# Fourier matrix tiles in eleven slots, eight of them in the short convolution's rows, loaded ahead of the transform

## The chip, the cores and the metric

The kernel runs on the 8 cores of one Trainium2 chip. Each core computes one of the eight samples of the batch with the same program, and no data passes between cores. The metric is the device time of the slowest core, in microseconds (us). A core has five engines with instruction streams of their own: PE (TensorE, matrix products), DVE (VectorE), ACT (ScalarE), POOL (GpSimd) and SP (SyncE, which here only issues DMAs). The streams meet in semaphores. An engine that waits for a semaphore does nothing that stands behind that wait in its own stream.

## The reference

Two layers of a diffusion backbone over 2048 latent tokens and 256 context tokens, 1024 channels. One combined input projection feeds four parallel mixers; the one that matters here is the Fourier mixer, with 256 channels in 4 groups of 64:

```python
xg = z[..., OFF_F:OFF_P].astype(jnp.float32).reshape(b, n, FOURIER_GROUPS, FOURIER_GROUP)
xfour = jnp.fft.fft2(xg, axes=(1, 3), norm="ortho").real.astype(z.dtype).reshape(b, n, FOURIER_WIDTH)
o_f = xfour @ w_br_f
```

The other three are attention with rotated queries and keys, a gated short convolution (`gb * dwconv3(gc * xs)`) and centred pooling. Their gated sum is projected, added to the stream, and a gated convolutional MLP follows. In the second (last) layer the context tokens only give keys and values.

## The kernel before

The stream of a core stands in SBUF with channels on the partitions and tokens along the row: tile 0 is the 256 context tokens, tiles 1 to 4 are 512 latent tokens each. Every engine's program is written out by hand in the order in which it runs; `up(...)` marks what an instruction finishes, `at(...)` waits for that, `free(...)` waits until the readers of a buffer are done. `plan()` runs through the kernel once and hands out buffer slots in turn: `Slots(n)` is a pool of n slots, `add` gives a name the next slot, and `prior` keeps who held it before.

A layer begins with the norm and the modulation of all five tiles. PE then computes keys, values and the Fourier mixer's input for each tile (`kvf`, tiles 0 to 4). For the latent tiles `k_head` on DVE rotates the keys with cosines and sines (`krope`, two slots, loaded by SP for tiles 1 to 4 in turn). In layer 0 PE also multiplies, between these steps, blocks of the modulation weights (`wmod`, 1 MB in HBM, written to SBUF as 512 KB), which POOL loads into a ring of four slots that also carries the input projection (`win`) and the MLP's weights.

Then comes the transform over the tokens, as matrix products. PE first transforms along the channels (`xl`, eight steps, after DVE has set a padding column to zero behind the last `k_head`); ACT copies the results to `xcl`. The transform proper runs over `kt` = 0, 1 (two halves of the output) and `i` = 0 to 7. For each (kt, i) there is one matrix tile `dft`, 128 x 2 x 512 bf16 or 256 KB, and PE makes four products of 128 x 512 with it. Two short products with `alt` close each `kt`, and 18 tiny ones (`fn`) the whole. Layer 0 has ahead of it the same for the context tokens, with two tiles of 128 KB (`dftc`). So layer 0 uses 18 tiles and layer 1 uses 16. All are loaded by SP from HBM, into three slots in the buffer `mreg`, which later holds the attention's exponentials. SP issues the first three tiles early; each later one waits until PE has finished the tile that held its slot.

After the transform PE projects the short convolution's inputs (`sp`, written by ACT to rows 0 to 2 of the buffer `big`; DVE uses rows 3 to 5), then pooling, queries, attention and the gates follow.

`big` has eight rows of 2306 columns. At the start of the kernel it is the landing place of the input `x`, which PE transposes (`xt`); in the layers' first phase rows 0 and 1 hold norm results and then `xcl`, and rows 6 and 7 the Fourier mixer's input. At a layer's end it holds the MLP's hidden rows, last read by the product `dp` of the last group.

Of the kernel before, what the change touches and what calls it, by code (L numbers as in the profile page):

```python
# [403 lines left out]
def plan():  # L404

    ro = Slots(1)
    ring, tf, rs, tb, mh, wd = Slots(4), Slots(2), Slots(2), Slots(2), Slots(6), Slots(6)
    wb, wo, sq, kr = Slots(2), Slots(1), Slots(2), Slots(2)

    def gates(l, c, ti):  # L410
        rs.add(("acc", l, c, ti))
        for i in range(4):
            tb.add(("gt", l, c, ti, i))
            if i:
                tf.add(("t2", l, c, ti, i))

    def norm2(l, ti):
        for k in range(8):
            sq.add(("sq", l, 1, ti, k))
        rs.add(("rstd", l, 1, ti))  # L420

    def head(what, l, j, ti):
        h = (what, l, j, ti)
        tb.add(("hsq", h))
        tb.add(("y", h))
        rs.add(("hr", h))
        tf.add(("t1", h))
        if ti > 0:
            kr.add(("krope", l, ti))
            tf.add(("t2", h))  # L430

    def first_half(h):
        tf.add(("qc", h))
        tb.add(("hsq", h))
        tb.add(("y", h))

    def second_half(h):
        if h[3] > 0:
            tf.add(("t1", h))
            tf.add(("t2", h))  # L440
        rs.add(("hr", h))

    def quotient(l, ci):
        tf.add(("num", l, ci, 0))
        tf.add(("num", l, ci, 1))
        rs.add(("den", l, ci))

    for blk in range(8):
        ring.add(("wmod", 0, blk))
    for l in range(DEPTH):  # L450
        ring.add(("win", l, 0))
        ring.add(("win", l, 1))
        if l == 0:
            for blk in range(8, 24):
                ring.add(("wmod", 0, blk), ahead=blk % 2)
        for ti in range(5):
            head("k", l, 0, ti)
        for seg in segs_of(l):
            for kt, i in dft_steps(seg):
                mh.add(("dft", l, seg, kt, i), 2, "m")  # L460
            if seg == "lat":
                for kt in range(2):
                    for k in range(2):
                        tf.add(("fb", l, kt, k))
        for i in range(2, 8):
            ring.add(("win", l, i), to=i % 2 if l == 0 and i < 6 else None)
        for ti in range(1, 5):
            ro.add(("rope", l, ti))
        first_half(("q", l, 0, 1))
        second_half(("q", l, 0, 1))  # L470
        for ci, (ti, j, kts) in enumerate(chunks_of(l)):
            for blk in mods_in(l, ci):
                ring.add(("wmod", l + 1, blk), ahead=blk % 2)
            for ki in range(len(kts)):
                mh.add(("p", l, pairs_of(l).index((ci, ki))), 2, "m")
            if ci:
                quotient(l, ci - 1)
                if side_head(l, ci - 1):
                    second_half(side_head(l, ci - 1))
            if next_head(l, ci):  # L480
                first_half(next_head(l, ci))
                second_half(next_head(l, ci))
            if side_head(l, ci):
                first_half(side_head(l, ci))
        quotient(l, len(chunks_of(l)) - 1)
        for i in range(8, 24):
            ring.add(("win", l, i))
        for c in range(8):
            wb.add(("wbr", l, c))
            if c % 2:  # L490
                wo.add(("wout", l, c))
        for c in range(6):
            for ti in gate_tiles(l):
                gates(l, c, ti)
        order = pair_tiles(l)
        for n, ti in enumerate(order):
            gates(l, 6, ti)
            gates(l, 7, ti)
            if n:
                norm2(l, order[n - 1])  # L500
        norm2(l, order[-1])
        for j in range(NFF):
            ring.add(("wup", l, j))
            wd.add(("wdn", l, j), to=DOWN_SLOT[j])
    return ring, tf, rs, tb, mh, wd, ro, wb, wo, sq, kr


def build_once(first):
# [24 lines left out]
    with contextlib.ExitStack() as es:  # L533
# [30 lines left out]
        def signal(name):  # L564
            s = es.enter_context(nc.semaphore(name))
            sems[s.name] = s
            return s
# [11 lines left out]
        rot_done, sum_done = (signal(n) for n in ("rot_done", "sum_done"))  # L579

        ring_in = [signal(f"ring_in{i}") for i in range(4)]
        mh_in = [signal(f"mh_in{i}") for i in range(3)]
        wdn_in = [signal(f"wdn_in{i}") for i in range(6)]
        x_in = [signal(f"x_in{i}") for i in range(2)]
        out_in = [signal(f"out_in{i}") for i in range(2)]
        cb_in, sm_in, idf_in, bdpm_in = (signal(n) for n in ("cb_in", "sm_in", "idf_in", "bdpm_in"))
        wbr_in = [signal(f"wbr_in{i}") for i in range(2)]
        krope_in = [signal(f"krope_in{i}") for i in range(2)]
        wout_in, band_in, rope_in = signal("wout_in"), signal("band_in"), signal("rope_in")

        ringp, tfp, rsp, tbp, mhp, wdp, rop, wbp, wop, sqp, krp = plan()

        def ring_at(name):
            return ring[:, ringp.slot[name], :]
# [13 lines left out]
        def mh2_at(name):  # L608
            i = mhp.slot[name]
            return mreg[:, i:i + 2, :]  # L610
# [33 lines left out]
        hTf = hT[:, :, :].rearrange("p a b -> p (a b)").bitcast(F32)  # L644
        ost = hTf[:, 0:8192].rearrange("p (z s d) -> p z s d", z=2, s=4)
        pflat = pbuf[:, :, :].rearrange("p a b -> p (a b)").bitcast(F32)

        def rstd1_at(ti):
            return pflat[:, cols(ti)]
# [67 lines left out]
        def tensor_program(e):  # L717
# [130 lines left out]
            for l in range(DEPTH):  # L848
# [18 lines left out]
                if l < DEPTH - 1:  # L867
                    for t in range(2):
                        bk = claim("xc", l, t)
                        pe.wait_ge(at("fx", l, 0, 0), at("fx", l, 1, 0))  # L870
                        for k in range(2):
                            ins = mm(bk[:, k * 256:(k + 1) * 256],
                                     [(big[:, 6 + k, t * 128:(t + 1) * 128], cbs(CB_BDCS, 256))])
                        ins.then_inc(*up(acc_done, ("xc", l, t)))
                    bks = [claim("fo", l, k, 0) for k in range(2)]
                    for i in range(2):
                        d = mh2_at(("dft", l, "ctx", 0, i))
                        pe.wait_ge(at("dft", l, "ctx", 0, i), at("xcs", l, i))
                        for k in range(2):
                            ins = mm(bks[k][:, 0:256], [(xcs[:, i, k, 0, :], d[:, 0, 0:256]), (xcs[:, i, k, 1, :], d[:, 1, 0:256])],  # L880
                                     i == 0, i == 1)
                            if i == 1 or k == 1:
                                ins.then_inc(*up(acc_done, *([("fo", l, k, 0)] if i == 1 else []),
                                                 frees=[("dft", l, "ctx", 0, i)] if k == 1 else []))
# [21 lines left out]
                for kt in range(2):  # L906
                    bka = [claim("fa", l, kt, k) for k in range(2)]
                    bkb = [claim("fs", l, kt, k) for k in range(2)]
                    for i in range(8):
                        n = ("dft", l, "lat", kt, i)  # L910
                        d = mh2_at(n)
                        pe.wait_ge(at(*n), at("xcl", l, i))
                        for k in range(2):
                            mm(bka[k][:, :], [(xcl[:, i, k, 0, :], d[:, 0, :])], i == 0, False)
                            ins = mm(bkb[k][:, :], [(xcl[:, i, k, 1, :], d[:, 1, :])], i == 0, i == 7)
                            if i == 7 or k == 1:
                                ins.then_inc(*up(acc_done, *([("fs", l, kt, k)] if i == 7 else []), frees=[n] if k == 1 else []))
# [920 lines left out]
        def sync_program(e):  # L1838
# [6 lines left out]

            def dft(l, seg, kt, i):
                n = ("dft", l, seg, kt, i)
                sp.wait_ge(free(*mhp.prior[n]))
                if seg == "ctx":
                    e.dma_start(out=mh2_at(n)[:, :, 0:256], in_=dftc_d[i]).then_inc(*up(mh_in[mhp.slot[n] // 2], n, step=16))  # L1850
                else:
                    e.dma_start(out=mh2_at(n), in_=dftl_d[kt, i]).then_inc(*up(mh_in[mhp.slot[n] // 2], n, step=16))

            e.dma_start(out=cbt[:, 0:CB_BAND], in_=cb_d[:, 0:CB_BAND]).then_inc(*up(cb_in, ("cb",), step=16))
            e.dma_start(out=smalls[:, :], in_=smalls_d[:, :]).then_inc(*up(sm_in, ("smalls",), step=16))
# [9 lines left out]
            for l in range(DEPTH):  # L1865
                if l:
                    sp.wait_ge(free(("rope", l - 1, 4)), at("ob", l - 1, 7, 4, 7))
                krope(l, 1)
                krope(l, 2)
                if l:  # L1870
                    sp.wait_ge(at("dp", l - 1, len(GROUPS) - 1, 4, 7))
                steps = [(seg, kt, i) for seg in segs_of(l) for kt, i in dft_steps(seg)]
                for st in steps[:3]:
                    dft(l, *st)
                krope(l, 3)
                krope(l, 4)
                for st in steps[3:]:
                    dft(l, *st)
                sp.wait_ge(free(("krope", l, 3), ("krope", l, 4)))
                e.dma_start(out=cbt[:, CB_BAND:NCB], in_=cb_d[:, CB_BAND:NCB]).then_inc(*up(band_in, ("band", l), step=16))  # L1880
# [58 lines left out]
```

## Time and profile before

| | us |
|---|---|
| median of 3 runs | 3223.67 |
| lowest and highest of these | 2927.33, 3261.54 |
| the profiled execution's own time | 2926.55 |
| its span on the slowest core (core 1) | 2924.9 |
| spans of the eight cores | 2913.1 to 2924.9 |
| PE busy in that span | 2697.5 (92%) |
| DVE, ACT and POOL busy | 1830.0, 1459.0, 469.3 |

The span runs from a core's first to its last instruction; 1.6 us of the profiled execution lie around it. PE is the engine with the most work by far, so what counts is where PE stands idle, or works at a lower clock, and for whom.

### The profile page before, as it was taken

The page shows a single profiled execution, that of the slowest core. Times are in us where ns is not written, and L with a number is a line of the kernel's source. Part 1 is how long each engine was busy: PE and PEld are TensorE (multiplying, and loading weights), DVE is VectorE, ACT ScalarE, POOL GpSimd, SP SyncE. Part 2 cuts the span into 40 slices and gives each one's busy share as a digit, 9 for nine tenths or more (in the row PEclk, how much of TensorE's full clock was granted, in tenths as well). Part 3 has the DMA queues.
Part 4 walks back from the last instruction along what each step waited for, and adds up shares of the span by engine and source line. Part 5 has one row for each costly group of instructions (what it writes and reads, how often), then busy time and mean ns, then how long its engine had stood idle before and what let it go on. Part 6 is the DMA issues. An engine that isn't in the chain of part 4 may idle for free.

```text
span 2924.9 us, 44270 instructions; the slowest of 8 cores (2913.1 to 2924.9 us)
## 1 busy us (share of the span) xinstructions
PE 2697.5 (92%) x14156; PEld 1217.9 (42%) x14156; DVE 1830.0 (63%) x2473; ACT 1459.0 (50%) x2128; POOL 469.3 (16%) x507
## 2 busy tenths in 40 slices
PE   3788999989999899999987889999999989999996
PEld 3445333244545345555443342222444434444443
DVE  0524565555546688888896135555444568888897
ACT  5725999922224653333238259999222265333235
POOL 0101111133433200000000001111444330000000
PEclk8999999999999999999998999999999999999998
DMA  9553232021211220222100300001122122122202
GB/s 219 99 116 58 49 61 48 15 45 27 39 27 27 44 44 15 44 42 39 31 8 19 92 16 4 4 4 24 37 46 46 27 37 44 19 40 44 44 15 116
DMA packets 44158, 129.86 MB, mean 44 GB/s; under 512 B 4384, under 2 KB 5536, under 8 KB 43936
## 3 DMA queue, kind: packets, MB, share of 16 engines
q0 software_dynamic: 31264, 94.52, 18.6%
q1 hardware_dynamic: 12672, 32.50, 3.4%
q8 instruction: 124, 2.03, 0.3%
q14 instruction: 98, 0.80, 0.1%
HBM read 213.12 MB, written 8.39 MB: 76 GB/s over the span
## 4 chain that ended last, share of the span: by engine, by line
PE 78%; DVE 7%; ACT 7%; DMA 4%; issue 3%; POOL 1%; DVEq 0%; ACTq 0%; SPq 0%; POOLq 0%
PE ps L737 77%; ACT mreg L1258 2%; DMA big<-x 2%; DMA mreg<-dftl 2%; DVE rs L1547 1%; ACT hT L1149 1%; ACT hT L1128 1%; ACT hT L1275 1%; DVE tb L1507 1%; DVE tf L1540 0%; PE ps L825 0%; DVE big L1596 0%; ACT L1132 0%; PE ps L1102 0%; ACT mreg L1128 0%
## 5 line engine op out<-in xcount | busy, mean ns | idle before, releaser
L737 PE MATMUL ps<-hT,ring 128*128 128x512 bf16 (+1 forms) x6416 | 1424.7, 371 | 23.9 <-ACT hT L1275 7.4
L737 PEld LDWEIGHTS ps<-hT,ring 128*128 128x128 bf16 x6416 | 629.1, 98 | 719.4 <-issue 52.3
L1258 ACT ACTIVATE mreg<-ps 128x1024 bf16<-128x1024 f32 (+1 forms) x584 | 552.5, 1035 | 41.1 <-PE ps L737 37.5
L1268 ACT ACTIVATE tb<-ps 128x512 bf16<-128x512 f32 (+1 forms) x288 | 164.3, 572 | 486.1 <-PE ps L737 469.8
L1161 ACT ACTIVATE pbuf<-ps 128x512 bf16<-128x512 f32 (+1 forms) x396 | 219.8, 569 | 368.8 <-PE ps L737 293.7
L737 PE MATMUL ps<-mreg,VA 128*128 128x512 bf16 (+1 forms) x1168 | 354.7, 386 | 8.4 <-DVE tf L1540 8.0
L1424 DVE SCALAR_TENSOR_TENSOR latT<-ps,vecs,latT 128x512 f32<-128x512 f32 x384 | 281.4, 746 | 84.8 <-PE ps L737 84.4
L1586 DVE TENSOR_TENSOR tf<-ps,tb 128x512 f32<-128x512 f32 (+1 forms) x216 | 142.8, 661 | 279.8 <-ACT tb L1268 113.3
L737 PE MATMUL ps<-big,KTt 64*128 64x512 bf16 (+1 forms) x1168 | 229.3, 387 | 36.5 <-ACT mreg L1258 28.9
L737 PE MATMUL ps<-big,mreg 128*128 128x512 bf16 (+1 forms) x864 | 228.6, 373 | 23.6 <-DVE big L1660 23.1
L1764 POOL TENSOR_TENSOR rs<-rs,tf 128x512 f32<-128x512 f32 (+1 forms) x144 | 173.5, 1205 | 387.8 <-DVE tf L1586 386.7
L1298 ACT ACTIVATE big<-big 128x1280 bf16<-128x1280 bf16 (+1 forms) x88 | 97.7, 1110 | 252.5 <-DVE big L1654 252.4
L737 PE MATMUL ps<-big,VA 128*128 128x512 bf16 (+1 forms) x720 | 197.0, 366 | 0.2 <-DVE big L1660 0.2
L1577 DVE SCALAR_TENSOR_TENSOR latT<-ps,vecs,latT 128x512 f32<-128x512 f32 x256 | 171.8, 741 | 0.2 <-PE ps L737 0.2
L737 PEld LDWEIGHTS ps<-big,KTt 64*128 64x128 bf16 x1168 | 61.1, 93 | 261.5 <-issue 260.3
L737 PE MATMUL ps<-big,cbt 128*128 128x512 bf16 (+1 forms) x608 | 161.0, 369 | 0.8 <-DVE tf L1540 0.8
L1540 DVE COPY tf<-ps 128x512 f32<-128x512 f32 (+1 forms) x72 | 44.3, 656 | 146.8 <-PE ps L737 146.7
L737 PEld LDWEIGHTS ps<-big,mreg 128*128 128x128 bf16 x864 | 85.2, 99 | 119.1 <-issue 29.1
L737 PEld LDWEIGHTS ps<-mreg,VA 128*128 128x128 bf16 x1168 | 66.7, 97 | 142.0 <-issue 141.2
L1649 DVE SCALAR_TENSOR_TENSOR big<-pbuf,smalls_sb,big 128x1281 bf16<-128x1281 bf16 (+1 forms) x88 | 118.8, 1350 | 7.7
L1161 ACT ACTIVATE big<-ps 128x512 bf16<-128x512 f32 (+3 forms) x145 | 70.7, 539 | 105.0 <-PE ps L737 65.1
L1649 DVE SCALAR_TENSOR_TENSOR KTt<-pbuf,smalls_sb,KTt 128x1281 bf16<-128x1281 bf16 (+1 forms) x88 | 118.6, 1348 | 4.6
(119 smaller groups left out, 2607.1 us busy)
## 6 DMA issues: line engine op xcount, KB each, us to landing
ring<-wmod POOLq DMA_DIRECT2D x48, 512.0 KB, 6.4
ring<-win POOLq DMA_DIRECT2D x48, 512.0 KB, 7.1
ring<-wup POOLq DMA_DIRECT2D x44, 512.0 KB, 5.3
big<-x SPq DMA_DIRECT2D x4, 2048.0 KB, 20.1
mreg<-dftl SPq DMA_DIRECT2D x32, 256.0 KB, 3.1
out<-hT SPq DMA_DIRECT2D x4, 2048.0 KB, 7.8
mreg<-wdn POOLq DMA_DIRECT2D x24, 256.0 KB, 6.1
cbt<-wbr POOLq DMA_DIRECT2D x16, 320.0 KB, 8.2
```

The lines of the kernel that those rows point to most:

```text
L737: ins = e.matmul(out, a, b, start=start and i == 0, stop=stop and i == n - 1)
L1128: e.activation(out=sq_at(n, W), in_=resid(ti, k), func=AF.Square).then_inc(*up(sq_done, n))
L1161: e.activation(out=out, in_=in_, func=AF.Identity, **kw).then_inc(*up(evac_done, name, frees=[pname]))
L1258: e.activation(out=mh2_at(n)[:, :, 0:W], in_=ps[:, b0:b0 + 2, 0:W], func=AF.Exp, scale=0.125).then_inc(*up(exp_done, n, frees=[("s", l, pi ...
L1268: e.activation(out=tb_at(n, CW[ti]), in_=bank("g", l, c, ti, i)[:, 0:CW[ti]], func=AF.Sigmoid).then_inc(*up(gate_done, n, frees=[("g", l, ...
L1298: e.activation(out=hid(j)[:, c], in_=hid(j)[:, c], func=AF.Silu).then_inc(*up(silu_done, ("sl", l, j, p)))
L1424: e.scalar_tensor_tensor(r, bank("dp", l, g, ti, dch)[:, 0:CW[ti]], vecs[:, l, 0 if ti else 1, 5, dch:dch + 1], r, ALU.mult, ALU.add).then ...
L1540: e.tensor_copy(num[hh], bank("av", l, ci, hh)[:, 0:W]).then_inc(*up(quot_done, ("num", l, ci, hh), frees=[("av", l, ci, hh)]))
L1577: e.scalar_tensor_tensor(r, bank("ob", l, c, ti, dch)[:, 0:CW[ti]], vecs[:, l, s, 2, dch:dch + 1], r, ALU.mult, ALU.add).then_inc(*up(res_ ...
L1586: e.tensor_tensor(out, bank("bo", l, c, ti, i)[:, 0:W], tb_at(("gt", l, c, ti, i), W), ALU.mult).then_inc(*up(mul_done, ("gb", l, c, ti, i ...
L1649: e.scalar_tensor_tensor(dst[:, a1:b], u[:, a1 - 1:b - 1], smalls[:, o:o + 1], dst[:, a1:b], ALU.mult, ALU.add).then_inc(*up(conv_done, (" ...
L1764: e.tensor_tensor(acc, acc, t2, ALU.add).then_inc(*up(sum_done, ("ga", l, c, ti, i), frees=[("t2", l, c, ti, i)]))
```

## The change

The matrix tiles get a pool of their own with eleven slots in place of three in `mreg`. Slots 0 to 2 are the places in `mreg`; slots 3 to 10 are two tiles in each of rows 2 to 5 of `big`, columns 0 to 2047. Each slot has a semaphore of its own. SP issues the rotary tiles 1, 2 and 3 first, then waits until the rows of `big` are free (in layer 0 the last transpose of `x`, in layer 1 the last product of the MLP, for which it waited before too), then issues eleven matrix tiles in a row, then rotary tile 4, then the remaining matrix tiles (seven in layer 0, five in layer 1), each as its slot comes free. PE reads the tiles from the new places; its products and their order are the same.

```diff
-    wb, wo, sq, kr = Slots(2), Slots(1), Slots(2), Slots(2)
+    wb, wo, sq, kr, df = Slots(2), Slots(1), Slots(2), Slots(2), Slots(11)
...
-                mh.add(("dft", l, seg, kt, i), 2, "m")
+                df.add(("dft", l, seg, kt, i))
...
+        def dft_at(name):
+            i = dfp.slot[name]
+            if i < 3:
+                return mreg[:, 2 * i:2 * i + 2, :]
+            o = 1024 * ((i - 3) % 2)
+            return big[:, 2 + (i - 3) // 2, o:o + 1024].rearrange("p (a b) -> p a b", a=2)
...
             def dft(l, seg, kt, i):
                 n = ("dft", l, seg, kt, i)
-                sp.wait_ge(free(*mhp.prior[n]))
+                sp.wait_ge(free(*dfp.prior[n]))
...
-                krope(l, 1)
-                krope(l, 2)
-                if l:
-                    sp.wait_ge(at("dp", l - 1, len(GROUPS) - 1, 4, 7))
+                for ti in (1, 2, 3):
+                    krope(l, ti)
+                sp.wait_ge(at("dp", l - 1, len(GROUPS) - 1, 4, 7) if l else at("xt", 4, 7))
                 steps = [(seg, kt, i) for seg in segs_of(l) for kt, i in dft_steps(seg)]
-                for st in steps[:3]:
+                for st in steps[:11]:
                     dft(l, *st)
-                krope(l, 3)
                 krope(l, 4)
-                for st in steps[3:]:
+                for st in steps[11:]:
                     dft(l, *st)
```

In SP's order of layer 0 (`cbt<-rope` is a rotary tile, `dftc` and `dftl` are matrix tiles, `acc_done` counts PE's finished products and `head_done` DVE's key steps) this stood before:

```order
L1844 DMA cbt<-rope 128x1024 x2
L1850 DMA mreg<-dftc 128x2x256 x2
L1852 DMA mreg<-dftl 128x1024
L1844 DMA cbt<-rope 128x1024 [waits head_done] x2
L1852 DMA mreg<-dftl 128x1024 [waits acc_done] x15
L1880 DMA cbt<-cb 128x2560 [waits head_done]
```

and this stands now:

```order
7 L1851 DMA cbt<-rope 128x1024 x2
8 L1851 DMA cbt<-rope 128x1024 [waits head_done]
9 L1857 DMA mreg<-dftc 128x2x256 [waits acc_done]
10 L1857 DMA mreg<-dftc 128x2x256
11 L1859 DMA mreg<-dftl 128x1024
12 L1859 DMA big<-dftl 128x1024 x8
13 L1851 DMA cbt<-rope 128x1024 [waits head_done]
14 L1859 DMA mreg<-dftl 128x1024 [waits acc_done] x3
15 L1859 DMA big<-dftl 128x1024 [waits acc_done] x4
```

Eleven tiles follow one another with one wait ahead of them, rotary tile 4 stands behind them, and seven instead of fifteen latent tiles are left that wait for PE one by one.

SP's order of layer 1 before:

```order
15 L1844 DMA cbt<-rope 128x1024 [waits head_done,acc_done]
16 L1844 DMA cbt<-rope 128x1024
17 L1852 DMA mreg<-dftl 128x1024 [waits acc_done]
18 L1852 DMA mreg<-dftl 128x1024 x2
19 L1844 DMA cbt<-rope 128x1024 [waits head_done] x2
20 L1852 DMA mreg<-dftl 128x1024 [waits acc_done] x13
```

and now:

```order
20 L1851 DMA cbt<-rope 128x1024
21 L1851 DMA cbt<-rope 128x1024 [waits head_done]
22 L1859 DMA big<-dftl 128x1024 [waits acc_done]
23 L1859 DMA big<-dftl 128x1024 x3
24 L1859 DMA mreg<-dftl 128x1024 x3
25 L1859 DMA big<-dftl 128x1024 x4
26 L1851 DMA cbt<-rope 128x1024 [waits head_done]
27 L1859 DMA big<-dftl 128x1024 [waits acc_done] x4
28 L1859 DMA mreg<-dftl 128x1024 [waits acc_done]
```

Here too the wait of SP's row 17 moves behind a third rotary tile, eleven tiles go out behind it, and five of sixteen are left that wait for PE.

## Rows read from the trace of the kernel before

**Rows 1.** The page's chain that ended last, by line, whole span.

```profile
PE ps L737 77%; ACT mreg L1258 2%; DMA big<-x 2%; DMA mreg<-dftl 2%; DVE rs L1547 1%; ACT hT L1149 1%; ACT hT L1128 1%; ACT hT L1275 1%; DVE tb L1507 1%; DVE tf L1540 0%; PE ps L825 0%; DVE big L1596 0%; ACT L1132 0%; PE ps L1102 0%; ACT mreg L1128 0%
```

**Rows 2.** Waits of PE in the two transforms (us in total, times, longest).

```profile
PE ps L737 <- DMA mreg<-dftl: 9.6, 8, 4.8
...
PE ps L737 <- DMA mreg<-dftl: 11.0, 7, 6.4
```

**Rows 3.** Stretches: us, busy of PE, PEld, DVE, ACT, POOL, clock, DMA, GB/s.

```profile
143.16:173.63 30.47, 20.64 (x88) 6.88 (x86) 3.30 (x6) 3.26 (x7) 0.00 (x0) 0.83 0.70 189
1623.51:1655.34 31.83, 20.79 (x89) 7.08 (x87) 3.30 (x6) 3.26 (x7) 0.00 (x0) 0.84 0.72 181
...
173.63:199.70 26.07, 26.07 (x163) 13.39 (x163) 2.44 (x8) 7.72 (x14) 1.59 (x3) 0.93 0.34 61
```

**Rows 4.** PE's timeline (start, us): layer 0's closing products, layer 1's projection.

```profile
160.90 0.60 PE L737 MATMUL ps<-cbt,big 1*128 1x512 bf16 x2
...
172.32 1.38 PE L737 MATMUL ps<-cbt,big 1*128 1x512 bf16 x20
...
1655.34 14.85 PE L737 MATMUL ps<-hT,ring 128*128 128x512 bf16 x68
```

**Rows 5.** The chain in order of time (start, us, what), in and behind both transforms.

```profile
139.22 12.68 DMA mreg<-dftl
...
171.36 28.28 PE ps L737 x176
...
1625.48 10.27 DMA mreg<-dftl
...
1653.07 70.12 PE ps L737 x536
```

**Rows 6.** Matrix tile loads at 144.3, 1580.3 and 1626.3 us, with landing.

```profile
L1852 SPq DMA_DIRECT2D mreg<-dftl x1: 327/327/327, 144.3 to 144.3; - x1
...
DMA to landing us min/median/max: 9.3/9.3/9.3
...
L1852 SPq DMA_DIRECT2D mreg<-dftl x3: 328/431/433, 1580.3 to 1581.1; - x3
...
DMA to landing us min/median/max: 2.6/2.9/3.5
...
L1852 SPq DMA_DIRECT2D mreg<-dftl x1: 1156/1156/1156, 1626.3 to 1626.3; - x1
...
DMA to landing us min/median/max: 9.8/9.8/9.8
```

**Rows 7.** POOL's ring loads at 78.4 and 1618.3 us, with landing.

```profile
L1690 POOL DMA_DIRECT2D ring<-wmod x2: 533/536/538, 78.4 to 78.9; - x2
...
DMA to landing us min/median/max: 6.2/7.2/8.2
...
L1690 POOL DMA_DIRECT2D ring<-win x4: 548/563/573, 1618.3 to 1619.9; - x4
...
DMA to landing us min/median/max: 7.6/11.6/15.6
```

**Rows 8.** POOL's load at 105.4 us; PE's use of it, and the wait after.

```profile
L1690 POOL DMA_DIRECT2D ring<-wmod x1: 568/568/568, 105.4 to 105.4; - x1
...
DMA to landing us min/median/max: 6.7/6.7/6.7
...
114.47 0.54 PE L737 MATMUL ps<-scb,ring 128*128 128x2 bf16 x16
...
124.82 0.38 PE L737 MATMUL ps<-tb,cbt 128*128 128x512 bf16 x1 [2.43 <-ACT tb L1156]
```

**Rows 9.** Rotary tile 4 of layer 0: issue and landing; DVE's first use.

```profile
L1844 SPq DMA_DIRECT2D cbt<-rope x1: 328/328/328, 115.6 to 115.6; - x1
...
DMA to landing us min/median/max: 4.0/4.0/4.0
...
133.25 0.69 DVE L1392 TENSOR_TENSOR tf<-tb,cbt 128x512 f32<-128x512 bf16 x1 [0.17 <-DVE tb L1386]
```

More of the change, by code:

```diff
@@ L504, in plan @@
             wd.add(("wdn", l, j), to=DOWN_SLOT[j])
-    return ring, tf, rs, tb, mh, wd, ro, wb, wo, sq, kr
+    return ring, tf, rs, tb, mh, wd, ro, wb, wo, sq, kr, df
 def build_once(first):
@@ L581, in build_once @@
         ring_in = [signal(f"ring_in{i}") for i in range(4)]
-        mh_in = [signal(f"mh_in{i}") for i in range(3)]
         wdn_in = [signal(f"wdn_in{i}") for i in range(6)]
@@ L587, in build_once @@
         wbr_in = [signal(f"wbr_in{i}") for i in range(2)]
+        dft_in = [signal(f"dft_in{i}") for i in range(11)]
         krope_in = [signal(f"krope_in{i}") for i in range(2)]
         wout_in, band_in, rope_in = signal("wout_in"), signal("band_in"), signal("rope_in")
-        ringp, tfp, rsp, tbp, mhp, wdp, rop, wbp, wop, sqp, krp = plan()
+        ringp, tfp, rsp, tbp, mhp, wdp, rop, wbp, wop, sqp, krp, dfp = plan()
         def ring_at(name):
@@ L876, in tensor_program @@
                     for i in range(2):
-                        d = mh2_at(("dft", l, "ctx", 0, i))
+                        d = dft_at(("dft", l, "ctx", 0, i))
                         pe.wait_ge(at("dft", l, "ctx", 0, i), at("xcs", l, i))
@@ L910, in tensor_program @@
                         n = ("dft", l, "lat", kt, i)
-                        d = mh2_at(n)
+                        d = dft_at(n)
                         pe.wait_ge(at(*n), at("xcl", l, i))
@@ L1847, in dft @@
                 n = ("dft", l, seg, kt, i)
-                sp.wait_ge(free(*mhp.prior[n]))
+                sp.wait_ge(free(*dfp.prior[n]))
                 if seg == "ctx":
-                    e.dma_start(out=mh2_at(n)[:, :, 0:256], in_=dftc_d[i]).then_inc(*up(mh_in[mhp.slot[n] // 2], n, step=16))
+                    e.dma_start(out=dft_at(n)[:, :, 0:256], in_=dftc_d[i]).then_inc(*up(dft_in[dfp.slot[n]], n, step=16))
                 else:
-                    e.dma_start(out=mh2_at(n), in_=dftl_d[kt, i]).then_inc(*up(mh_in[mhp.slot[n] // 2], n, step=16))
+                    e.dma_start(out=dft_at(n), in_=dftl_d[kt, i]).then_inc(*up(dft_in[dfp.slot[n]], n, step=16))
             e.dma_start(out=cbt[:, 0:CB_BAND], in_=cb_d[:, 0:CB_BAND]).then_inc(*up(cb_in, ("cb",), step=16))
```

## The prediction

> **What bounds the kernel now.** I began with the chain that ended last, by line: PE's products make up 77% of it, and the loads of the matrix tiles 2% [rows 1]. A share of 2% of 2925 us is a hint and no price, so I went to the two places. PE's waits in the two transforms come to 9.6 us and 11.0 us, all on matrix tiles [rows 2]. That is still not the loss. The stretches last 30.47 us and 31.83 us, and PE's granted clock in them is 0.83 and 0.84 of 2.4 GHz [rows 3]: between its waits PE works in part at 1.2 GHz. Time lost to the clock is about (1 - 0.83) x 30.47 = 5.2 us and (1 - 0.84) x 31.83 = 5.1 us. The reader is to see that a wait of a few us costs PE twice, once idle and once slow afterwards.
>
> What a transform takes without waits can be built from rows. PE's 68 products of 128 x 512 behind the second transform take 14.85 us, the last one's 0.4 us of latency included [rows 4], so one follows the next every 0.216 us. A transform has 64: 13.8 us. The closing products add 0.53 (the row of 0.60 without its overlap) and 1.31 us (the row of 1.38) [rows 4]: 15.66 us in all. So 30.47 - 15.66 = 14.8 us are lost in layer 0 and 31.83 - 15.66 = 16.2 us in layer 1. Waits plus clock give the same (9.6 + 5.2 and 11.0 + 5.1), and I trust the figure for that.
>
> Both losses lie on the path. The chain goes through the tile loads and from them straight into 28.28 us of PE's products in layer 0 and 70.12 us in layer 1 [rows 5], with nothing between that waits for another engine. What starts earlier there ends earlier.
>
> **Part 1, the tiles that are loaded ahead.** SP will issue eleven tiles some 38 us ahead of layer 0's transform (the rotary tile 3 ahead of them goes out at 104) and 43 us ahead of layer 1's (1580.3 against 1623.51 [rows 3, 6]). Three tiles that went out alone 0.4 us apart landed 2.6 to 3.5 us later, thus 0.9 us apart [rows 6]; ten tiles' worth of bytes (two of the eleven in layer 0 are of half size) need about 10 us. All eleven are there when PE comes. In layer 0 these are two context tiles and nine latent ones, in layer 1 eleven latent ones.
>
> **Part 2, the tiles that are still loaded on the fly**, seven and five. Their requests start when PE frees the first slots, as now, and meet POOL's loads of the projection's weights, as now: four loads go out from 1618.3 to 1619.9 us and the last lands at 1635.5 [rows 7]. Undisturbed, PE comes to latent tile n at the transform's start + 0.864 n (four products), + 0.53 from the second half on. Layer 1: the tile requested at 1625.48 lands at 1635.75 [rows 5] and becomes tile 12, wanted at 1634.4: PE waits 1.5 us. Tile 13, requested at 1626.3, lands at 1636.1 [rows 6], wanted at 1636.8 after that wait; tiles 14 and 15 follow at 0.9 us on an empty queue, in time. Layer 0: the tile requested at 139.22 lands at 151.9 [rows 5], wanted as tile 10 at 152.3; the one requested at 144.3 lands at 153.5 [rows 6], wanted at 153.2: 0.5 us with the semaphore. The rest follow at 0.9. Left of the losses: 14.8 - 0.5 = 14.3 us and 16.2 - 1.5 = 14.7 us are won.
>
> **Part 3, the clock behind the transform.** Layer 0's projection starts on the low clock that the last waits leave: 26.07 us at 0.93 [rows 3], some 1.8 us lost. Without waits PE comes to it at full clock, and these 1.8 us are won too. Layer 1's 68 products show no such loss.
>
> **Part 4, what the burst disturbs.** In layer 0 it goes out from 104.5 to about 109 us, and POOL's load of a modulation block starts at 105.4, lands at 112.1 and is used by PE at 114.47 [rows 8]: 2.4 us of slack. Two loads of POOL alone land 2.0 us + 0.5 us of issue = 2.5 us apart; four that met matrix tiles land (1635.5 - 1625.9) / 3 = 3.2 us apart [rows 7]. By that nearest row the block comes 0.7 us later: no wait. The far bound is that all ten tiles' bytes pass first: 9 us later, PE waits 6.6 us, of which the next wait of PE on ACT, 2.43 us [rows 8], may give back a part. I take 0 and keep 6.6 for the range. A gain is excluded: of that stretch nothing is removed, and the three tiles that leave the queue at the kernel's start stood there behind the last load of `x`, so PE waited for nothing behind them.
>
> The Trainium skill (DMA: Bandwidth & Descriptors, Queues, rings and completion order) says that each DMA engine takes turns between the queues that have work, a packet at a time. By that rule a long backlog in SP's queue takes no more than its turn from POOL's load, and the sum is the one below; the 3.2 us against 2.5 us agree, though no row shows eleven tiles in the queue at once.
>
> Rotary tile 4 now stands behind the eleven on SP's queue. It waits for DVE until 115.6 as before, lands 4.0 us later, and DVE uses it at 133.25 [rows 9]: 13.6 us of slack, against at most 9 us. Cost 0. In layer 1 no load of POOL runs during the burst. The first rotary tiles and the loads of `x` keep their place ahead of the tiles, and PE's, ACT's, DVE's and POOL's orders don't change.
>
> **Sum.** 14.3 + 14.7 + 1.8 = 30.8 us. 2926.55 - 30.8 = 2895.8, so **2896 us**. This is made against the profiled execution, whose time lies within 1 us of the lowest of the three runs shown (2927.33); the median shown, 3223.67, is 10% above both, and I forecast an execution like the profiled one, 1.05% faster.
>
> **Rivals.**
> 1. *The late tiles set the pace.* If each of the tiles still loaded on the fly takes the 3.2 us of a load beside POOL's, and not 0.9, tile 15 of layer 1 lands at 1635.75 + 3 x 3.2 = 1645.4, wanted at 1638.5, and the last of layer 0 at 151.9 + 5 x 3.2 = 167.9, wanted at 156.7: 18.1 us of waits in place of 2.0. The gain is 30.8 - 16.1 = 14.7 us, **2912 us**. For it speaks that a deeper queue brings no more bandwidth; against it that POOL's loads end at 1635.5 [rows 7].
> 2. *The time is given back.* The transform gets shorter, but something that doesn't hang on it sets the projection's end: **2926 us**. Against it stands the chain [rows 5]; only the projection's weights could do it, and in layer 1 the last of the four loads lands at 1635.5 [rows 7], while the projection would begin at 1640.7.
> 3. *Slower: rotary tile 4.* DVE handles the keys of tile 4 and behind them, in its order, sets the padding that PE waits for ahead of `xl`. Each us that rotary tile 4 lands after 133.25 [rows 9] is a us of PE. To eat the whole gain it has to land at 164, which is (164 - 119.6) / 10 = 4.4 us for each tile ahead of it; at 5.5 us the kernel takes **2938 us**. The rows show 0.9 alone and 3.2 in a crowd: at 3.2 it would land at 151.6, 18 us late, and the time would be 2914.
>
> On this third one the skill's same page (Anatomy of one DMA) gives a price per DMA of 2.0 us plus bytes / 436e3, an estimate of 2.6 us for 256 KB. Were ten such prices to be paid one after another, the tile would come 12 us late and the time be 2908; the spacing of 0.9 us [rows 6] speaks against that reading.
>
> **How the numbers follow.** My forecast, with its bounds (6.6 us of part 4 against, the 2.0 us of part 2 for) and the few us by which the slowest core changes from one execution to another (the cores' spans reach from 2913.1 to 2924.9), has 0.75 and spans 2887 to 2906. The late tiles have 0.12, the time given back 0.07, slower than before 0.04, something better than my bounds 0.02. The range reaches to the late tiles: **2887 to 2914**. A difference of 2% is 58.5 us, about what a measurement of this kernel can tell from no change; the whole loss in both transforms is 33 us with the clock behind them. So faster by over 2% has 0.02, within 2% has 0.95, slower by over 2% has 0.03.
>
> **What would show it.** The stretch from the first latent product to the projection should fall to about 16.2 us in layer 0 and 17.2 us in layer 1, at a granted clock near 1.0; waits on `dftl` should sum to about 2 us, all on tiles 11 and later. The projection behind layer 0's transform should take 24.3 us in place of 26.07. PE should start layer 0's transform at 143.2 as now, and layer 1's at 1623.5 - 16.1 = 1607.4. I am wrong if PE waits for modulation blocks between 114 and 136 us, if DVE waits for rotary tile 4, or if waits on `dftl` stay above 10 us.

## The result, and the profile after

The changed kernel takes 2900.51 us in the median of all 7 runs (lowest 2897.93) against 2949.59 (lowest 2924.77) of the kernel before beside it. The ratio is 0.9897, with a 95% interval of 0.9874 to 0.992: 1.0% faster, clear of no change. Both kernels have executions that lie several per cent higher, in which the cores of one die show a lower granted clock; the ratio, and all that follows, leaves them out.

The list of the cores (span and mean granted clock, the changed kernel) shows first that the slowest core is another one: core 2, and no longer core 1, on which the forecast was worked out. Which core it is changes between executions of one kernel: in the four of the changed kernel that the ratio counts it is core 2, 5, 5 and 4.

```profile
core 1: 2894.8 us, clock 0.978
core 2: 2898.2 us, clock 0.975
```

In the page's chain by line (whole span, core 2) the matrix tiles, 2% in [rows 1], are at 0%, and POOL's modulation blocks (`ring<-wmod`) have come in:

```profile
PE ps L744 78%; ACT mreg L1265 2%; DMA big<-x 2%; DVE rs L1554 1%; ACT hT L1156 1%; ACT hT L1135 1%; DVE big L1603 1%; DVE tb L1514 1%; ACT hT L1282 0%; PE ps L832 0%; DVE tf L1547 0%; ACT L1139 0%; PE ps L1109 0%; DMA mreg<-dftl 0%; DMA ring<-wmod 0%
```

The stretches that answer to [rows 3], on core 1 of the changed kernel (us; busy us and instructions of PE, PEld, DVE, ACT, POOL; granted clock; DMA share; GB/s):

```profile
141.06:159.62 18.56, 16.25 (x88) 6.86 (x87) 3.30 (x6) 3.27 (x7) 0.00 (x0) 1.00 0.85 194
1607.28:1624.88 17.60, 16.24 (x89) 6.84 (x87) 3.30 (x6) 3.15 (x7) 0.00 (x0) 1.00 0.83 191
```

On core 1 the transforms took 30.47 and 31.83 us at a clock of 0.83 and 0.84; now they take 18.56 and 17.60 at 1.00. PE's waits in them on this core, 9.6 and 11.0 us in [rows 2], are

```profile
PE ps L744 <- DMA mreg<-dftl: 2.3, 2, 1.4
...
PE ps L744 <- DMA big<-dftl: 1.4, 2, 1.1
```

Where the time went is best seen as a mean over the eight cores, each stage measured in each core's trace between the same instructions: the key phase from the end of the last transpose of `x` to the first latent product, the transform from there to the end of its closing products, the rest to the first scores of attention. All in us; "control" is a second profiled execution of the changed kernel, below.

| stage (mean of 8 cores) | before | after | control |
|---|---|---|---|
| start to last transpose | 74.1 | 74.2 | 73.2 |
| key phase, layer 0 | 66.4 | 67.6 | 66.7 |
| transform, layer 0 | 30.7 | 17.6 | 17.4 |
| to the scores, layer 0 | 89.9 | 89.7 | 89.8 |
| scores to layer 1's transform | 1357.1 | 1357.0 | 1357.1 |
| transform, layer 1 | 29.8 | 17.3 | 18.0 |
| to the scores, layer 1 | 79.0 | 79.0 | 79.1 |
| rest | 1190.9 | 1191.1 | 1191.2 |
| span | 2917.8 | 2893.3 | 2892.3 |

Nothing was given back behind the transforms. The one stage that got longer is the key phase. There, on core 2, POOL's block that was asked for at 108.8 us needs 11.2 us (a block took 6.7 in [rows 8]), and rotary tile 4, behind the eleven tiles on SP's queue, needs 16.1 (4.0 in [rows 9]):

```profile
L1697 POOL DMA_DIRECT2D ring<-wmod x1: 531/531/531, 108.8 to 108.8; - x1
...
DMA to landing us min/median/max: 11.2/11.2/11.2
...
L1851 SPq DMA_DIRECT2D cbt<-rope x1: 328/328/328, 116.5 to 116.5; - x1
...
DMA to landing us min/median/max: 16.1/16.1/16.1
```

The rotary tile is there at 132.6, in time for DVE at 136.3. The blocks are not: this one comes at 120.0, and the next, asked for at 117.8, needs 9.8 us and comes at 127.6. PE's timeline on core 2 (start, us, instruction, idle before):

```profile
117.44 1.95 PE L744 MATMUL ps<-ring,hT 128*128 128x128 bf16 x32
120.16 0.54 PE L744 MATMUL ps<-scb,ring 128*128 128x2 bf16 x16 [0.77 <-DMA ring<-wmod]
...
126.60 0.38 PE L744 MATMUL ps<-tb,cbt 128*128 128x512 bf16 x1 [0.55 <-DVE tb L1393]
127.74 0.56 PE L744 MATMUL ps<-scb,ring 128*128 128x2 bf16 x16 [0.76 <-DMA ring<-wmod]
128.17 3.57 PE L744 MATMUL ps<-hT,ring 128*128 128x512 bf16 x8
131.53 3.08 PE L744 MATMUL ps<-ring,hT 128*128 128x128 bf16 x32
```

Two waits of 0.8 us are all that the wait list shows for these blocks. But behind the second, which follows idle time that was there anyway, the 32 products that take 1.95 us at 117.44 take 3.08 at 131.53, at low clock. Core 2's key phase is 69.7 us, 2.1 above the mean and 3.3 above the mean of the kernel before. Its stretches (columns as in [rows 3]), first the whole key phase before and after, then the low clock within the last:

```profile
72.54:138.19 65.65, 52.07 (x512) 32.10 (x510) 40.36 (x86) 51.89 (x100) 11.90 (x17) 0.92 0.56 101
...
76.47:146.19 69.72, 53.89 (x512) 33.51 (x510) 40.34 (x86) 51.86 (x100) 11.94 (x17) 0.90 0.67 128
...
127.10:133.90 6.80, 6.16 (x47) 3.98 (x48) 1.77 (x5) 1.76 (x3) 1.78 (x2) 0.50 1.01 224
```

Past 100 us, every core of the kernel before has one such stretch of 3.4 us at 0.5 in its key phase. So have six cores of the changed kernel, with a key phase of 66.5 to 67.3 us; cores 2 and 4, with 69.7 and 69.3, have 6.8 us of it. Core 0 waits for blocks as long as core 2 does (1.5 us) and has no more than the 3.4, so the length of the waits alone does not decide it.

### The profile page after: what moved, and what is told of

It reads as the page before. It is cut to its first block, busy times and chain, and to the rows that moved or that the text cites. A ratio compares the mean times of both kernels' runs of the same rounds, so it can differ in the third digit from the quotient of the medians.

```text
span 2898.2 us, 44255 instructions; the slowest of 8 cores (2889.3 to 2898.2 us)
## 1 busy us (share of the span) xinstructions
PE 2687.4 (93%) x14156; PEld 1219.0 (42%) x14156; DVE 1829.7 (63%) x2473; ACT 1457.5 (50%) x2128; POOL 469.8 (16%) x507
## 4 chain that ended last, share of the span: by engine, by line
PE 79%; DVE 7%; ACT 6%; issue 3%; DMA 3%; POOL 1%; DVEq 0%; ACTq 0%; SPq 0%; POOLq 0%
PE ps L744 78%; ACT mreg L1265 2%; DMA big<-x 2%; DVE rs L1554 1%; ACT hT L1156 1%; ACT hT L1135 1%; DVE big L1603 1%; DVE tb L1514 1%; ACT hT L1282 0%; PE ps L832 0%; DVE tf L1547 0%; ACT L1139 0%; PE ps L1109 0%; DMA mreg<-dftl 0%; DMA ring<-wmod 0%
## 5 line engine op out<-in xcount | busy, mean ns | idle before, releaser
L744 PE MATMUL ps<-big,mreg 128*128 128x512 bf16 (+1 forms) x864 | 230.1, 375 | 23.6 <-DVE big L1667 23.1
L1305 ACT ACTIVATE big<-big 128x1280 bf16<-128x1280 bf16 (+1 forms) x88 | 97.8, 1111 | 267.2 <-DVE big L1661 267.2
L744 PEld LDWEIGHTS ps<-big,mreg 128*128 128x128 bf16 x864 | 85.6, 99 | 120.2 <-issue 30.7
L744 PEld LDWEIGHTS ps<-mreg,VA 128*128 128x128 bf16 x1168 | 66.7, 97 | 142.0 <-issue 141.2
```

Source lines behind the costliest of these rows:

```text
L744: ins = e.matmul(out, a, b, start=start and i == 0, stop=stop and i == n - 1)
L1305: e.activation(out=hid(j)[:, c], in_=hid(j)[:, c], func=AF.Silu).then_inc(*up(silu_done, ("sl", l, j, p)))
```

## The experiments

All were timed in two groups, each on one chip beside the kernel before (2925.64 and 2926.49 us in the median of the executions that count). Stage times are those of the profiled execution, as means over the cores where no core is named; the stretches have the columns of [rows 3].

**1. The burst of layer 0 earlier** (e1_early), behind the last transpose, where SP's queue is idle:

```diff
-                for ti in (1, 2, 3):
+                for ti in (1, 2, 3) if l else (1, 2):
                     krope(l, ti)
...
-                krope(l, 4)
+                for ti in (4,) if l else (3, 4):
+                    krope(l, ti)
```

> The changed kernel, but in layer 0 SP issues the eleven matrix tiles right behind the last transpose of x (about 75 us), ahead of rotary tile 3, and not at 105 us. Theory (the burst collides with POOL's modulation blocks, and each short wait of PE costs a stretch at 1.2 GHz besides): between the last transpose and the first latent product the mean over the cores goes from 67.6 back to 66.4 us or a little less, the cores that now take 69.3 to 69.7 us lose 3 us, waits of PE on modulation blocks between 110 and 136 us vanish, and the slowest core gains 1 to 3 us: ratio to the kernel before 0.988 to 0.989. Rival (the 1.2 us are scatter between executions): the mean stays at 67 to 68 and the ratio at 0.9897. Second rival (the burst collides with the blocks loaded at 79 us instead): PE waits for those between 90 and 100 us, and nothing is won.

The waits on modulation blocks are gone on six of eight cores (0.1 and 0.6 us on the two others; 0.6 to 1.8 us on all eight of the changed kernel, 0.4 and 1.2 us on two of the kernel before). The key phase is 65.7 to 65.8 us on four cores and 67.6 to 68.4 on the other four; that pair of values stands in the kernel before as well (65.6 to 66.1 on five cores, where the 3.4 us at 0.5 begin at 111 to 115 us, 67.4 to 67.7 on three, where they begin at 126). The two blocks loaded beside the burst take 10.6 and 14.3 us on core 4, and its PE does not wait for them: the second rival is out. So the collision and its removal are shown; its price in the mean, 66.9 against 67.6 us and against the control's 66.7, is no larger than the scatter in this run (all runs together are read under 6). The time: ratio 0.9917 (0.9899 to 0.9934), held up by the profiled execution of 2912.52 us; the four others that the ratio counts take 2896.7 to 2899.6. In the profiled one cores 4 and 5 worked at a granted clock of 0.81 from about 90 to 263 us, but for 3.4 us at 0.5; without them the mean key phase is 66.4 us. Core 4, a part of the key phase, then the transform and what follows it:

```profile
90.00:113.00 23.00, 21.39 (x206) 12.57 (x204) 17.08 (x34) 17.97 (x35) 3.37 (x5) 0.81 0.70 144
...
141.89:160.94 19.05, 19.05 (x88) 7.69 (x87) 3.36 (x6) 3.03 (x7) 0.00 (x0) 0.81 0.78 187
160.94:265.26 104.32, 97.35 (x718) 59.70 (x717) 35.12 (x65) 34.32 (x69) 8.12 (x13) 0.81 0.35 59
```

**2. POOL's loads held back** (e2_hold): the tiles that are still loaded on the fly get the DMA engines alone.

```diff
+                pool.wait_ge(at("dft", l, "lat", 1, 7))
                 for i in range(2, 8):
                     load_in(l, i)
```

> The changed kernel, but POOL waits, ahead of its loads of the projection's weights (and the modulation blocks behind them), until the last matrix tile of the layer has landed. Theory (the tiles that are still loaded on the fly are late only since they share the DMA engines with these loads): no wait on matrix tiles is left, both transforms take 15.7 to 15.9 us on all cores in place of 17.5 and 17.2 in the mean; the weights, asked for about 8 us into the transform, land 6.6 us later, just in time, so the projection waits under 1 us, and the kernel gains 2 to 3 us on the changed one: ratio 0.9885 to 0.989. Rival (the late tiles are late by the latency of their own queue): the transforms stay at 17 us, and the projection's weights come later too: ratio 0.990 to 0.992.

No wait on a matrix tile is left on any core, and the transforms take 15.9 us in both layers. The five tiles on the fly in layer 1 land 2.6 to 4.1 us after their request (core 3); in the changed kernel they took 9.0 to 9.6 (core 2). The late tiles were late by the crowd alone (core 3, the loads and the transform of layer 1):

```profile
L1860 SPq DMA_DIRECT2D big<-dftl x4: 327/327/328, 1605.8 to 1608.4; - x4
L1860 SPq DMA_DIRECT2D mreg<-dftl x1: 327/327/327, 1609.2 to 1609.2; - x1
...
DMA to landing us min/median/max: 2.6/3.7/4.1
...
1604.67:1620.59 15.92, 15.92 (x89) 7.00 (x87) 3.31 (x6) 3.27 (x7) 2.16 (x4) 1.00 0.73 172
```

The weights come just in time on three cores of eight in layer 0 and five in layer 1; the others wait up to 1.2 us. The two stages up to the scores take 90.2 and 80.2 us (89.7 and 79.0 in the changed kernel), so that some 1.8 of the 3.0 us won in the transforms are lost behind them. The mean span is 2892.1 (2893.3 after), the ratio 0.9908 (0.9893 to 0.9923): the stage behaves as the theory has it, the gain of about 1 us can't be told from none.

**3. Eleven slots, nothing ahead** (e3_no_ahead):

```diff
-                for ti in (1, 2, 3):
+                for ti in (1, 2, 3, 4):
                     krope(l, ti)
-                sp.wait_ge(at("dp", l - 1, len(GROUPS) - 1, 4, 7) if l else at("xt", 4, 7))
+                sp.wait_ge(at("kT", l, 0, 4))
...
-                krope(l, 4)
```

> The changed kernel with its eleven slots, but no tile ahead: SP issues all four rotary tiles first and then waits until the last key tile is done (about 139 us in layer 0, 1604 us in layer 1), and only then issues the eleven matrix tiles. Theory (what is won is the time ahead, since in the crowd of POOL's loads a tile takes 8 to 13 us however many slots there are): PE waits 6 to 9 us for the first tiles and goes on at low clock; each transform takes 21 to 26 us, so less than two thirds of the gain is left, ratio 0.992 to 0.996. Rival (eleven requests in flight are enough, the time ahead is not needed): transforms of 17 to 18 us, ratio 0.990.

The whole gain is gone, more than I had expected: ratio 1.0005 (0.9993 to 1.0017). In layer 0 PE waits for the first context tile, ahead of the transform as I measure it: the key phase is 81.8 us and the transform 15.9, together 97.8 (97.1 before, 85.2 after). In layer 1 the first tile holds up the start of the transform: the stage ahead of it is 6.1 us longer than in the changed kernel, and the transform takes 24.5 us (17.3). In layer 0 the first tile, half a tile in bytes, lands with the last of the three loads that POOL sent out around it (core 7):

```profile
L1857 SPq DMA_DIRECT2D mreg<-dftc x1: 648/648/648, 134.8 to 134.8; - x1
...
who waited for it (us, times):
  PE ps L744: 16.5, 1
...
DMA to landing us min/median/max: 14.8/14.8/14.8
```

```profile
L1697 POOL DMA_DIRECT2D ring<-win x2: 536/552/568, 133.8 to 134.4; - x2
L1697 POOL DMA_DIRECT2D ring<-wmod x1: 548/548/548, 134.9 to 134.9; - x1
...
DMA to landing us min/median/max: 8.0/10.9/14.5
```

134.8 + 14.8 = 149.6, and POOL's last is in at 134.9 + 14.5 = 149.4; on the other cores, too, the two land within 0.3 us of each other. Eleven slots with no tile ahead are worth no more here than three slots with three tiles ahead.

**4. The kernel before with POOL's loads held back** (e4_before_hold; the line of experiment 2 in the kernel before):

> The kernel before with its three slots, but POOL waits, ahead of its loads of the projection's weights, until the last matrix tile of the layer has landed. Theory (of the 15 us lost in each transform about half was the crowd of POOL's loads and half the turn of three slots, in which a tile takes 2.6 to 3.3 us): waits on matrix tiles stay, at 1.4 us for each tile; the transform takes 22 to 24 us in place of 30, and the projection then waits about 4 us for its weights, so that 3 to 4 us are won for each layer: ratio 0.997 to 0.998. Rival (the crowd is the whole cause): the transform takes under 19 us. Second rival (three slots are the whole cause): it stays at 28 us or more, and the ratio is over 1.

The transforms take 23.6 and 23.9 us against 30.7 and 29.8: half of the loss was the crowd, half the turn of three slots, in which a tile takes 2.4 to 3.5 us (core 1, layer 0; the transform and its loads):

```profile
136.59:159.41 22.82, 17.74 (x88) 6.20 (x86) 3.36 (x6) 3.26 (x7) 1.63 (x3) 1.00 0.64 181
...
L1853 SPq DMA_DIRECT2D mreg<-dftl x13: 327/328/328, 137.7 to 153.7; - x13
...
DMA to landing us min/median/max: 2.4/2.8/3.5
```

PE then waits 4.4 and 4.1 us for the projection's weights, and with these waits the stages up to the scores grow by 6.4 and 6.8 us. The ratio is 1.0008 (0.9987 to 1.003), so the price that I gave (0.997 to 0.998) is not borne out, and the second rival's ratio is; but its cause isn't, since the transforms did shrink by 6 to 7 us. All of it went to weights that came later.

**5. Seven slots, seven ahead** (e6_seven):

```diff
-    wb, wo, sq, kr, df = Slots(2), Slots(1), Slots(2), Slots(2), Slots(11)
+    wb, wo, sq, kr, df = Slots(2), Slots(1), Slots(2), Slots(2), Slots(7)
...
-                for st in steps[:11]:
+                for st in steps[:7]:
...
-                for st in steps[11:]:
+                for st in steps[7:]:
```

> The changed kernel with seven slots and seven tiles ahead in place of eleven. Theory (a tile that is asked for as the transform begins takes 8 to 10 us to land in the crowd of POOL's loads, so the tiles there at the start must cover that time; eleven cover 9.5 us, seven 6 us, three 2.6 us): PE waits 3 to 5 us at the tile that reuses the first slot, and works at low clock for a while after; transforms of 19 to 22 us, ratio to the kernel before 0.992 to 0.995. Rival (a tile takes 2.6 to 3.3 us by its own queue, the kernel before lost its time to the turn of three slots): 16 to 17.5 us, ratio as with eleven.

PE waits 4.1 and 4.7 us, the transforms take 22.5 and 23.1, a little over what I gave, and the ratio is 0.995 (0.9932 to 0.9969). On core 1 one wait does it in layer 1, at tile 7, the first on the fly. PE's timeline and the stretch:

```profile
1616.53 1.03 PE L744 MATMUL ps<-big 128*128 128x512 bf16 x4
1622.53 1.50 PE L744 MATMUL ps<-big 128*128 128x512 bf16 x4 [4.98 <-DMA big<-dftl]
...
1628.31 3.48 PE L744 MATMUL ps<-mreg,big 128*128 128x512 bf16 x12
```

```profile
1611.32:1635.64 24.32, 19.34 (x88) 7.61 (x87) 3.30 (x6) 3.35 (x7) 0.00 (x0) 0.86 0.79 192
```

24.32 is 15.9 of work (the transform of experiment 2), 4.98 of waiting and (1 - 0.86) x 24.32 = 3.4 us of low clock behind it. By the number of tiles ahead, the key phase and the transform of layer 0 together take 97.8 us (none ahead), 97.1 (three, the kernel before), 88.7 (seven), 85.2 (eleven).

**6. Experiments 1 and 2 together, and the changed kernel beside it** (e5_early_hold, e7_control):

> Both edits together: in layer 0 the eleven tiles go out right behind the last transpose of x, and POOL holds its loads of the projection's weights back until the last matrix tile of the layer has landed. Theory (each edit took away one collision, and they don't touch each other): no wait of PE on modulation blocks and none on matrix tiles; key phase of layer 0 at 65.7 to 67.6 us on every core (two values that differ by a stretch at low clock), both transforms at 15.7 to 16.2 us; 2 to 4 us under the changed kernel run beside it, 2893 to 2897 us, ratio to the kernel before 0.988 to 0.990. Rival (what is left is the clock's scatter between executions, and the two collisions are within it): the stages improve, but the time is that of the changed kernel within 1 us.

> The changed kernel once more, beside the other two on the same chip: 2896 to 2901 us, ratio to the kernel before 0.989 to 0.992; key phase of layer 0 67 to 68 us in the mean over the cores with waits on modulation blocks on at least four of them, transforms 17 to 17.5 us. Rival to the theory of the burst: the key phase at 66.4 us and no such waits.

Together: 2895.43 us in the median (2894.58 to 2899.97), ratio 0.9895 (0.988 to 0.9911). Key phase 65.6 to 67.5 us, no wait on a matrix tile, transforms 15.9 us, waits on modulation blocks on one core (1.2 us), up to 1.2 us for the projection's weights; mean span 2891.5. The control: 2898.2 in the median, ratio 0.9902 (0.9884 to 0.992), waits on modulation blocks on all eight cores (0.4 to 1.3 us), but a key phase of 66.7 us, below the 67 to 68 that I gave and only 0.3 above that of the kernel before; transforms 17.4 and 18.0. The stages improve as the theory says, and the median is 2.8 us lower, but the intervals overlap: by the slowest core's time alone the two can't be told apart. The mean span over the eight cores scatters less. It is 2890.9 to 2892.1 us in the five executions of the two edits together, and 2892.3 to 2893.5 in the control's four: the edits are worth about 1.4 us in the mean.

The price of the burst can be read in the same way, from all runs. Where the eleven tiles go out at about 105 us, the key phase of layer 0 takes 67.6 (changed kernel), 67.2 (experiment 2) and 66.7 us (control). Where they go out earlier or are three, it takes 66.4 (kernel before), 66.4 (experiment 4), 66.4 (both edits) and 66.4 (experiment 1, without cores 4 and 5), and with seven tiles at about 105 us it takes 66.2 (experiment 5). So the burst of eleven at 105 us costs 0.3 to 1.2 us in the mean.

## Why the prediction was right or wrong

*What bounds the kernel now.* Right. The loss was idle time plus low clock, and both left together: the clock in the transforms of core 1 went from 0.83 and 0.84 to 1.00.

*Part 1, tiles ahead.* Right, and experiments 3 and 5 show that it is the time ahead that pays, not the slots: in the crowd a tile takes 7 to 15 us, and only tiles that are there cover that. In layer 0 the burst was slower than my 10 us, since it met POOL's blocks (11.7 to 20.0 us from issue to landing on core 2); in layer 1, alone, a tile took 3.6 to 6.4 us. A transform without waits takes 15.9 us (experiment 2) and not my 15.66.

*Part 2, late tiles.* The mechanism was right (experiment 2). I had 0.5 and 1.5 us of waits; the means are 1.35 and 0.95, with 0.5 to 2.7 and 0 to 3.0 from core to core. Together 2.3 for my 2.0.

*Part 3, the clock behind the transform.* Mis-sized. Of the 1.8 us, 1.5 are there on core 1, whose stage up to the scores goes from 91.4 to 89.9; on the other seven cores of the kernel before it took 89.6 to 89.8 already. As a mean it is 0.2.

*Part 4, what the burst disturbs.* The value was wrong, the bound held. I took 0 from the spacing of four loads, 0.7 us late. On core 2 the four blocks from 106 us on took 8.5, 11.2, 9.8 and 9.6 us; on the eight cores of the kernel before such a block took 5.1 to 7.6. PE waited on every core, which was my own sign of being wrong, and core 2's key phase is 3.3 us above the mean before, clock included; in the mean it is 1.2. By the Trainium skill's rule that I named there (DMA: Bandwidth & Descriptors, Queues, rings and completion order) each DMA engine takes turns between the queues, a packet at a time. Experiment 3's half tile, which landed only with the last of three loads of POOL, is not what turns of equal bytes would give; if the queues took turns there, the turns were far from equal. What a packet of either queue holds, no row tells.

*Rivals.* The late tiles cost 2.3 us and not 18; nothing was given back behind the transforms; rotary tile 4 landed 3.7 us before DVE used it, from 13.6 us of slack, so that rival was nearer than it looked, and still far from its price. The price per load that I named with it is fitted in the Trainium skill (DMA: Bandwidth & Descriptors, Anatomy of one DMA) to loads that GpSimd issues; the tiles are issued by SP.

*Sum.* 2895.8 forecast, 2900.5 measured. From one profiled execution to the other I forecast 30.8 us less, and it is 26.7 (2926.55 to 2899.86). Core 1 was not the kernel: its two transforms took 62.3 us, the mean 60.4 (core 7 had 63.0), and only on core 1 were there 1.8 us of low clock behind them. With the means in place of core 1's values my terms give 27.3. The mean over the cores fell by 24.5: the transforms without waits are longer than I had (0.5), the waits are 0.3 longer, short idle time and low clock beside them cost 0.7, and the key phase 1.2. That the slowest core fell by 2.2 us more than the mean is scatter between executions.

On core 1 I forecast a span of 2924.9 - 30.8 = 2894.1, and it is 2894.8. That is partly luck: its transforms and the stage behind the first gave 11.9 + 14.2 + 1.5 = 27.6 us, and 2.5 more came from stages that the change does not touch, 2.0 of them ahead of the last transpose.

*How the numbers follow.* This is the step that failed: "A difference of 2% is 58.5 us, about what a measurement of this kernel can tell from no change". The measurement tells ±0.23%, and the measured 1.0% is four times that. I had a gain of 1.05% from terms whose bounds were all on one side of zero, and put 0.95 on "within 2%" as if it were no change. In the sum the mechanism was right, and the terms that were mis-sized are part 3 (1.8 us, in the mean 0.2) and part 4 (0 us, in the mean 1.2, because in the burst POOL's blocks took up to 11.7 us and not 6.7).

## What to carry to other kernels

Work a forecast out on all cores, or at least on the mean and the slowest: which core is the slowest changes from one execution to the next, and a term that stands on one core (part 3) need not stand on the others. The mean over the cores also shows gains of 1 us that the slowest core hides (experiment 6). More buffers help only as far as the loads go out ahead of the crowd that they would meet: count how many uses of the tiles already there cover the landing time in that crowd, not the landing time alone. Here eleven tiles cover 9.5 us of layer 1's transform, a landing took 7.5 to 12.3, and 0 to 3.0 us of waiting were left. And price a wait of PE from the stretch, idle and clock, not from the wait list.

## What the runs showed of the hardware that I had not expected

One wait of PE of 4.98 us lengthened its stretch by 24.32 - 15.9 = 8.4 us (experiment 5). Shorter waits don't always cost a slow stretch besides: waits of up to 1.4 us left the transforms of core 1 at 1.00 (above), and one of 2.9 us left that of experiment 5's core 4 at 1.00, while two of 1.2 and 1.8 us in one transform of the changed kernel's core 4 came with 0.92. Both are layer 1, the changed kernel first:

```profile
1606.44:1627.40 20.96, 17.92 (x89) 7.31 (x87) 3.30 (x6) 3.27 (x7) 0.00 (x0) 0.92 0.79 176
...
1606.08:1625.10 19.02, 16.15 (x89) 7.00 (x88) 3.37 (x6) 3.27 (x7) 0.00 (x0) 1.00 0.90 233
```

Two cores worked at a granted clock of 0.81, between the two levels, for some 170 us of one execution (experiment 1, cores 4 and 5), while cores 6 and 7 beside them were at 1.00 in their transforms. It began at 90 us, well ahead of the transform, and went on though PE was busy all through the 19.05 us of that. Each of the two lost the same 14.6 us in the stage up to the scores (104.3 against 89.7). What set it off, no row shows.
